# Attention gates and branch products with tokens on the partitions, the merged result turned before the output projection, and memory places handed over by halves

**Profile.** The page is one execution under the profiler, slowest core; times in us unless marked ns, Lnnn a source line. Parts: engine busy times, 40 slices in busy tenths (PEclk is TensorE's granted clock), DMA queues, the critical chain, the costliest instruction groups (busy, mean ns, idle before and its releaser), DMA issues.

```text
span 1104.9 us, 13192 instructions
## 1 busy us (share of the span) xinstructions
PE 1069.0 (97%) x5084; PEld 461.6 (42%) x5084; DVE 278.3 (25%) x653; ACT 167.3 (15%) x355; POOL 22.7 (2%) x45
## 2 busy tenths in 40 slices
PE   9999999999999999999999999999999999999997
PEld 6588885633333333333333333333333333233333
DVE  3076431332222222222222222222222111122212
ACT  2154430210010011001100000000000000000002
POOL 0221100000000000000000000000000000000000
PEclk9999999999999999999999999999999999999999
DMA  9935437899999999999999999999999999999997
GB/s 367 386 129 205 165 152 306 323 417 429 431 429 432 431 432 431 433 431 431 432 431 432 430 432 431 432 431 431 432 429 433 429 432 431 432 431 432 431 425 283
DMA packets 38356, 432.71 MB, mean 392 GB/s; under 512 B 4288, under 2 KB 6720, under 8 KB 12352
## 3 DMA queue, kind: packets, MB, share of 16 engines
q1 hardware_dynamic: 38192, 432.17, 92.6%
q10 hardware_dynamic: 144, 0.26, 0.1%
HBM read 431.36 MB, written 1.05 MB: 391 GB/s over the span
## 4 chain that ended last, share of the span: by engine, by line
PE 67%; DMA 22%; SPq 9%; DVE 1%; issue 0%; ACT 0%; DVEq 0%
PE bank L1098 26%; DMA raw<-in_w_gate_up 22%; PE bank L1121 12%; PE bank L660 8%; SPq L526 5%; PE bank L664 5%; PE bank L687 4%; SPq L529 3%; PE bank L1070 3%; PE bank L1020 3%; PE bank L938 2%; PE bank L1137 1%; PE bank L945 1%; PE bank L740 1%; PE bank L726 1%
## 5 line engine op out<-in xcount | busy, mean ns | idle before, releaser
L1098 PE MATMUL bank<-raw,xT 128*64 128x512 f32 x2048 | 462.0, 597 | 26.8 <-DMA raw<-in_w_gate_up 26.3
L1098 PEld LDWEIGHTS bank<-raw,xT 128*64 128x64 f32 x2048 | 140.1, 137 | 320.7 <-issue 254.9
L1121 PE MATMUL bank<-raw,actT 128*64 128x512 f32 x992 | 225.0, 595 | 0.0
L1121 PEld LDWEIGHTS bank<-raw,actT 128*64 128x64 f32 x992 | 68.7, 137 | 127.4 <-issue 119.0
L1747 DVE TENSOR_SCALAR gated<-cst,posc,gates 128x128 f32<-128x128 f32 x64 | 19.3, 343 | 278.9 <-PE bank L1070 278.9
L1799 DVE TENSOR_TENSOR gub<-bank,bias_gu 128x512 f32<-128x512 f32 x64 | 43.9, 685 | 160.4 <-PE bank L664 160.4
L1806 DVE COPY ev_gu<-bank 128x512 f32<-128x512 f32 x32 | 22.1, 692 | 219.4 <-PE bank L1098 219.4
L1423 ACT COPY ev_gu<-bank 128x512 f32<-128x512 f32 x32 | 18.7, 585 | 375.3 <-PE bank L1098 375.3
L1070 PE MATMUL bank<-ev,gated 64*128 64x512 f32 x248 | 61.6, 615 | 0.0
L660 PE MATMUL bank<-hT,front_raw 128*128 128x256 f32 x256 | 58.6, 382 | 0.0
L1020 PE MATMUL bank<-x_res,onehot 128*64 128x512 f32 x248 | 58.5, 592 | 0.0
(11 more groups left out here) (257 smaller groups left out, 593.0 us busy)
## 6 DMA issues: line engine op xcount, KB each, us to landing
raw<-in_w_gate_up SPq DMA_DIRECT2D x122, 2048.0 KB, 45.2
raw<-in_w_down SPq DMA_DIRECT2D x60, 2048.0 KB, 44.6
raw<-in_w_gate_up SPq DMA_DIRECT2D x11, 1024.0 KB, 7.8
front_raw<-in_w_in SPq DMA_DIRECT2D x5, 2048.0 KB, 23.2
raw<-in_w_down SPq DMA_DIRECT2D x12, 512.0 KB, 19.6
front_raw<-in_w_branch_mla SPq DMA_DIRECT2D x1, 2048.0 KB, 7.8
front_raw<-in_w_branch_dsa SPq DMA_DIRECT2D x1, 2048.0 KB, 7.7
front_raw<-in_w_out SPq DMA_DIRECT2D x1, 2048.0 KB, 10.6
```

The lines of the kernel that those rows point to most:

```text
L1098: mm = pe.matmul(GU[pair][half * SLOTS:(half + 1) * SLOTS, :], xT[:, c, b, :], w[:, at:at + BLK], start=u == 0 and k == 0, stop=last and k ...
L1121: mm = pe.matmul(DN[half * SLOTS:(half + 1) * SLOTS, :], actT[:, c, u, :], w[:, at:at + BLK], start=u == 0 and c == 0, stop=u == DN_UNITS ...
```

**Starting point.**

| what | us |
|---|---|
| median of 3 runs | 1106.72 (1106.64 to 1108.73) |
| the profiled execution's own time | 1106.74 |
| its span | 1104.9 |
| PE busy | 1069.0 (97%) |
| DMA, mean rate over the span | 392 GB/s |
| start of the first expert matmul | 211.77 |

**Computes.**

```python
h = rms_norm(x); z = h @ W_in            # heads' projections and two gates of width 1024
y_a = latent_attention(z)                # 8 heads of 64: 256 x 512
y_b = sparse_attention(z)                # 8 heads of 64: 256 x 512
merged = sigmoid(gate_a) * (y_a @ W_bA) + sigmoid(gate_b) * (y_b @ W_bB)
x = x + merged @ W_out
x = x + moe_ffn(rms_norm(x))             # router, top 4 of 32 experts, clamped SwiGLU
out = rms_norm(x)
```

**Patch.**

- **Gates by tokens.** A gate unit is now taken as 512 channels at once: `hT` of 128 tokens is stationary, the weights move with 512 columns. There are 8 products of 8 matmuls, each cut in two blocks of four, which stand where the 16 blocks stood. ACT copies after every second block, and multiplies by the token's factor in the same instruction. `spread_rstd`, the diagonal and the multiplications on POOL are gone.
- **Branches by tokens.** The branch weights are laid out by column halves on the host: unit n holds columns 512n to 512n+511 of both branches. `branch(n, i, t)` is 4 matmuls with 512 moving columns, and there are 8.
- **A turn.** The merged result has tokens on the partitions, so PE transposes it (`turn_merged`, 8 transposes for each half n) and ACT copies it into `mT`. The projection's first part is split into channel halves, with the second turn between them.
- **Places by half.** SP loads places 9, 10 and 11 in halves of 1 MB as soon as each half's buffers are dead.

```diff
             def gate_block():
...
+                p, part = divmod(g_n, 2)
+                n, t = U_G + p // TT, p % TT
+                if part == 0:
+                    if t == 0:
+                        landed_front(pe, n)
+                    if p >= 2:
+                        pe.wait_ge(g_ok, p - 1)
+                    else:
+                        pe.wait_ge(z_ok, 7 + p)
+                for c in range(4 * part, 4 * part + 4):
+                    mm = pe.matmul(ZB[t][:, :], hT[:, c, t * P:(t + 1) * P], unit3(n)[:, c, :], start=c == 0, stop=c == KC - 1)
+                if part:
+                    mm.then_inc(g_ps, 1)
                 g_n += 1
...
-            spread_rstd()
...
+            def branch(n, i, t):
+                q = 4 * n + 2 * i + t
+                if n:
+                    pe.wait_ge(br_ok, q - 3)
                 o = (mlaT, dsaT)[i]
+                gemm((SB, VB)[i][t][:, :], lambda c: o[:, c, t * P:(t + 1) * P],
+                     lambda c: br_w[n][:, i, c, :], 4).then_inc(br_ps, 1)
+            def turn_merged(n):
+                for t in range(TT):
+                    pe.wait_ge(mg_ok, 2 * n + t + 1)
+                    bank = (TB, SB)[n][t]
+                    for k in range(4):
+                        tr = turned(bank[:, k * P:(k + 1) * P], sg[:, n, t, 0, k * P:(k + 1) * P])
+                    tr.then_inc(mg_ps, 1)
...
-                    if t == 0 and n == 0:
-                        pe.wait_ge(br_ok, 2 * (c + 1))
+                    if n == 0:
+                        pe.wait_ge(merged_ok, 2 * (c // 4) + t + 1)
...
-            project(0, 0)
-            project(1, 0)
+            project(0, 0, range(4))
+            project(1, 0, range(4))
+            turn_merged(1)
+            project(0, 0, range(4, 8))
+            project(1, 0, range(4, 8))
             project(0, 1, range(4))
...
-                act.copy(sgT[:, g_n % KC, g_n // KC, :], ZB[g_n % 2][:, 0:TOKENS]).then_inc(g_ok, 1)
+                if part:
+                    act.wait_ge(g_ps, p + 1)
+                    k, t = divmod(p, TT)
+                    act.activation(sg[:, k % 2, t, k // 2, :], ZB[t][:, :], ACT.Copy, scale=stat[:, t:t + 1]).then_inc(g_ok, 1)
...
+            for n in range(2):
+                for t in range(TT):
+                    act.wait_ge(mg_ps, 2 * n + t + 1)
+                    act.copy(mT[:, 4 * n:4 * n + 4, t * P:(t + 1) * P],
+                             (TB, SB)[n][t][:, :].rearrange("p (c t) -> p c t", c=4)).then_inc(merged_ok, 1)
...
+            for q in range(8):
+                n, i, t = q // 4, q // 2 % 2, q % 2
+                gate_of = sg[:, n, t, i, :]
+                dve.wait_ge(br_ps, q + 1)
+                dve.wait_ge(sig_ok, 2 * n + t + 1)
+                dve.tensor_tensor(gate_of, gate_of, (SB, VB)[i][t][:, :], ALU.mult).then_inc(br_ok, 1)
+                if i:
+                    dve.wait_ge(br_ok, q + 1)
+                    dve.tensor_tensor(sg[:, n, t, 0, :], sg[:, n, t, 0, :], gate_of, ALU.add).then_inc(mg_ok, 1)
...
-            pool.wait_ge(row_ok, 1)
-            for g in range(2 * KC):
-                pool.wait_ge(g_ok, g + 1)
-                gate_of = sgT[:, g % KC, g // KC, :]
-                pool.tensor_tensor(gate_of, gate_of, rstd_row, ALU.mult).then_inc(sg_ok, 1)
```

More of the change, by code:

```diff
@@ L143, in laid_out @@
                                 .reshape(P, UP_Q), ukv[..., 0:NOPE].reshape(P, -1), ukv[..., NOPE:].reshape(P, -1)], axis=1),
-        "w_branch_mla": a["w_branch_mla"],
-        "w_branch_dsa": a["w_branch_dsa"],
+        "w_branch": np.stack([a[k][0].reshape(4, P, 2, BLK).transpose(1, 2, 0, 3) for k in ("w_branch_mla", "w_branch_dsa")],
+                             axis=2).reshape(P, 2, UNIT),
         "w_out": a["w_out"],
@@ L302, in build @@
         x_sq = sem("x_sq")
-        row_ok = sem("row_ok")
-        sg_ok = sem("sg_ok")
+        mg_ok = sem("mg_ok")
+        mg_ps = sem("mg_ps")
+        merged_ok = sem("merged_ok")
         x_rs = sem("x_rs")
@@ L432, in build @@
         up_kv = unit(U_UP)[:, 2 * HEADS * QK:2 * HEADS * QK + HEADS * (NOPE + V_DIM)]
-        br_w = [unit(U_BR + i)[:, 0:4 * D].rearrange("p (c n) -> p c n", c=4) for i in range(2)]
+        br_w = [unit(U_BR + n).rearrange("p (i c n) -> p i c n", i=2, c=4) for n in range(2)]
         def z_weight(n, c):
@@ L454, in used_up @@
             elif n < U_BR:
-                eng.wait_ge(g_ps, 4 * (n - U_G + 1))
+                eng.wait_ge(g_ps, 2 * (n - U_G + 1))
             elif n < U_WO:
-                eng.wait_ge(br_ps, KC)
+                eng.wait_ge(br_ps, 4 * (n - U_BR + 1))
             else:
@@ L461, in build @@
         FRONT_LOADS = [len([n for n in range(FRONT_UNITS) if n % RING == s]) for s in range(SLOTS_W)]
+        MORE = {(U_WO + 1) % RING: 2, ORDER[7]: 1, ORDER[8]: 1, ORDER[11]: 1}
         def arrived(slot):
-            return 16 * (FRONT_LOADS[slot] + (2 if slot == (U_WO + 1) % RING else 0))
+            return 16 * (FRONT_LOADS[slot] + MORE.get(slot, 0))
         def landed_expert(eng, j, place):
@@ L517, in load_front @@
                 elif n < U_WO:
-                    sp.dma_start(br_w[n - U_BR], w_br_v[n - U_BR]).then_inc(done, 16)
+                    sp.dma_start(unit(n), w_branch[:, n - U_BR]).then_inc(done, 16)
                 elif n == U_WO:
@@ L673, in _ @@
             open_clock(7)
[L675 to L680, removed]
             z_n = 0
@@ L917, in _ @@
             pe.wait_ge(s_mx, 12)
-            branch(0, 0)
+            branch(0, 0, 0)
             pair_values(10)
-            branch(0, 1)
+            branch(0, 0, 1)
+            pe.wait_ge(pv_ok, 4)
+            branch(0, 1, 0)
+            branch(0, 1, 1)
             landed_front(pe, U_BR + 1)
[L922 to L927, removed]
+            branch(1, 0, 0)
+            branch(1, 0, 1)
+            pe.wait_ge(pT_ok, 12)
+            turn_merged(0)
+            branch(1, 1, 0)
+            branch(1, 1, 1)
             landed_front(pe, U_WO)
             landed_front(pe, U_WO + 1)
-            pe.wait_ge(g_ok, 16)
-            pe.wait_ge(pT_ok, 12)
+            pe.wait_ge(g_ok, 8)
             def project(t, n, chunks=range(KC)):
                 for c in chunks:
-                    if t == 0 and n == 0:
-                        pe.wait_ge(br_ok, 2 * (c + 1))
+                    if n == 0:
+                        pe.wait_ge(merged_ok, 2 * (c // 4) + t + 1)
                     w = unit3(U_WO)[:, c, :] if n == 0 else last_out[:, :, c, :]
@@ L1359, in _ @@
             out_of(11)
-            for mc in range(0, KC, 2):
-                act.wait_ge(sg_ok, KC + mc + 2)
-                act.activation(sgT[:, mc:mc + 2, :, :], sgT[:, mc:mc + 2, :, :], ACT.Sigmoid).then_inc(sig_ok, 1)
+            act.wait_ge(g_ok, 8)
+            for n in range(2):
+                for t in range(TT):
+                    act.activation(sg[:, n, t, :, :], sg[:, n, t, :, :], ACT.Sigmoid).then_inc(sig_ok, 1)
+            for n in range(2):
+                for t in range(TT):
+                    act.wait_ge(mg_ps, 2 * n + t + 1)
+                    act.copy(mT[:, 4 * n:4 * n + 4, t * P:(t + 1) * P],
+                             (TB, SB)[n][t][:, :].rearrange("p (c t) -> p c t", c=4)).then_inc(merged_ok, 1)
             def x1T_out(j, t, c0, n, bank):
```

59 lines of the change are left out of this document (17 added, 42 removed).

**Effect.** The kernel needs nearly the same time, 0.14% more.

The changed kernel takes 1108.46 us (median of 20 runs, 1107.57 to 1109.23), the kernel before 1106.85 (20 runs, 1105.76 to 1109.21). The ratio is 1.0014 with an interval of [1.0008, 1.0021]: 1.6 us slower, between 0.9 and 2.3. The forecast was 1107.6, 0.9 us more than before, with a range of 1106.2 to 1109.4. The profiled execution of the changed kernel took 1108.71 us, its span 1106.8.

What follows compares the result with a forecast made beforehand. PE bounds the front stage, the DMA the end, and PE's arrival at the experts sets the DMA's start. Terms -0.45 - 0.48 - 0.20 + 1.76 + 0.25 = +0.9 us on 1106.72 gave 1107.6 us, range 1106.2 to 1109.4.

Steps and rivals of the forecast that it cites:

- PE's front at face value: Front stage: PE's arrival at the experts sets the DMA's start, so PE's gain or loss there is the whole kernel's.
- The fourth rival: Experts: the 0.9 us loss vanishes in PE's lead over the DMA, giving 1106.7; chance 0.08.
- spread_rstd, -0.45: PE's front stage: removing spread_rstd's two matmuls from the chain saves 0.45 us.
- Gates, -0.48: Gate blocks on PE: 16 blocks of 3.46 us become 16 of 3.43, saving 0.48 us.
- Branch products, -0.20: Branches on PE: 64 matmuls of 256 columns become 32 of 512, saving 0.20 us.
- Sixteen transposes, +1.76: Turning the merged result on PE: 16 transposes at 0.110 us each add 1.76 us.
- The hand-over, +0.25: Behind the second turn: PE waits for ACT's copy of the first four transposes, about 0.25 us, bounds 0 and 1.3.
- ACT's copies, POOL, the halves, 0 each: Front stage: wider gate copies on ACT, POOL's dropped multiplications and loads by half each change the time by 0.
- The third rival: End of the front stage: loads bind there and halves save 2.4 us, giving 1105.2; chance 0.05.
- the first (wider copy): Attention batches: ACT's wider gate copy gets on the path, 1.9 us more, giving 1109.5; chance 0.10, with the longer hand-over.

Runs made afterwards that it cites:

- the pair: Changed kernel with spread_rstd's two matmuls put back on PE, their result unread: 1109.29 us, ratio 1.0022 to the kernel before.
- the kernel with four turns: Changed kernel with every transpose of the merged result issued four times, same result: 1113.11 us, ratio 1.0066 to the kernel before.
- The early turn: Changed kernel with the second turn of the merged result ahead of the projection's second group of four matmuls: 1108.13 us, ratio 1.0015 to the kernel before.
- before with spread_rstd moved: Kernel before, with spread_rstd's two matmuls and DVE's row copy moved into PE's wait ahead of the first turn of probabilities: 1107.2 us, ratio 1.0.
- after again: The changed kernel profiled and timed once more, nothing edited: 1108.91 us, ratio 1.0021 to the kernel before.

**Why the prediction was right, and where its terms were off.**

**The claim that carries it, PE's front at face value, held.** The table shows it over 18.5 us of shift in both directions. The fourth rival (the loss vanishes in PE's lead) would have had T - E fall as E grew; it did not, and the waits for weights are 40 with 26.0 us in sum, where before had 40 with 26.3. The mechanism agrees with the prediction's: the DMA pauses before PE frees the first place, in all eleven profiles (66 GB/s or less in the last full quarter of a microsecond ahead of that issue), also with 13.74 us less ahead of it. But the pause is only some half a microsecond long, and the loads just ahead of it are paced by PE as well, so the pause by itself is not what the one-for-one rests on.

**The terms**, each from the chain:

- *spread_rstd, -0.45:* the row of 0.45 is gone and comes back with the pair. But in the one profile t0 did not come earlier: before 19.85 + 0.45 + 13.73 = 34.03 us of PE, after 33.96, begun 0.08 later. The first matmuls ran 0.38 slower in after, and how fast they run differs between executions of one kernel too (below). The first and last of before's three rows:

```profile
4.59 19.85 PE bank L687 x64
...
24.89 13.73 PE bank L687 x32
```

- *Gates, -0.48:* a block went from 3.46 to 3.44, so 16 x 0.02 = -0.32, and -0.30 is what the other terms leave of E - t0. Mis-sized by 0.18, since I took the projection's 3.43 for the block.
- *Branch products, -0.20:* from 143.08 to 172.64 are 29.56 us, and 28.84 before. Less one turn (0.87) that is -0.15.
- *Sixteen transposes, +1.76:* 2 x 0.87 = 1.74. The Trainium skill, "TensorE: Matmul & The Clock Gate", Part 4 (PE-mode transpose), gives 275 ns for one; 32 in a row at 0.109 each show that the duration is no price where they follow one another.
- *The hand-over, +0.25:* this is the term that was too small. The two projections take 18.55 us (172.64 to 191.19), 17.17 before: +1.38. Of it 0.87 is the turn, 0.24 the wait that was forecast, and 0.27 the longer projection behind the wait (10.57 for 24 records against 10.30 in the kernel with four turns), by my reading its first weight load. The prediction had such loads elsewhere (the 3.65 against 3.46 of a block) and left out this one, so the hand-over cost 0.51, twice the forecast. The early turn, which loses both, saves 0.51.
- *ACT's copies, POOL, the halves, 0 each:* all three held. The third rival (halves pay) and the first (wider copy) fall by their own experiments.

From t0 to E the sum of the prediction is +1.33 (the +0.9 without spread_rstd's -0.45, rounded), and the profiles have +1.80: 0.26 more in the hand-over with its open load, 0.18 in the gates, 0.05 in the branches, 0.02 less in the transposes. With the -0.45 it makes +1.35 where +0.9 was forecast, half as much again; the runs say +1.6 (0.9 to 2.3), and the same kernel run again +2.3 by its ratio (1.3 to 3.3). The forecast lies at the lower end of the first and under the second; the 1.35 lies in both. "Within 0.2%" was the likeliest case and is what came, but it would have come as well with terms off by half a microsecond more.

**What the prediction's own checks said.** It wanted the first expert matmul at 212.7 and found 213.57; branches and projections 1.8 longer, and found 0.72 + 1.38 = 2.10; one new wait of 0.1 to 0.4, and found 0.24; a pause of the DMA, and late items at 29.1, and found both. The first of these checks is off by 0.9, of which 0.47 is in the terms above, and 0.45 is spread_rstd's, which the later start and the slower first matmuls of that one execution hid. For the same reason the product of 512 columns did not end 0.45 earlier, as the prediction wanted.

What stays open: the runs' difference of +1.6 agrees with the +1.35 of the terms, but its interval is too wide to confirm them one by one. The terms between t0 and E rest on E - t0, which repeats to 0.01. The -0.45 rests on the row of 0.45 that goes and comes; no time shows it.

**What to carry to other kernels.**

Where one stage is bound by PE and the next by the DMA, look for the pause of the DMA between them, and at what releases the loads just ahead of it. Here all of them waited for PE, every microsecond of the first stage counted in full, and the finer loads within it counted nothing. Look at the length of the pause too: here it was half a microsecond, and loads that came later by more than that would bind. An operand turned on PE cost 0.109 us a transpose here, and behind the last one the wait for the copy and what I take for a weight load that nothing covers; one more product between the turn and its reader gave back 0.51 us here. A change of one or two microseconds is read from a stretch between two marks in the chain, since the run's time has more jitter than that.

**What the hardware showed that I had not expected.**

**The first matmuls run at the lower clock for a different time in each execution.** t0 lies between 37.80 and 40.93 us in the eleven profiles, though the work ahead of it differs by 0.45 at most. The chain gives the stretch ahead of t0 as 33.12 us at the least and 35.51 at the most among the profiles with no pair in it (with the pair put back, 35.98). Durations of the first matmuls of line 687 in the first 8 us (ns, min/median/max); in the kernel with four turns, whose stretch is 33.13:

```profile
L687 PE MATMUL bank<-front_raw,hT x8: 592/592/685, 4.7 to 7.8; 128*128 128x512 f32 x8
```

in after:

```profile
L687 PE MATMUL bank<-front_raw,hT x6: 592/592/1192, 4.7 to 7.7; 128*128 128x512 f32 x6
```

in before with spread_rstd moved, the 35.51:

```profile
L687 PE MATMUL bank<-front_raw,hT x4: 1061/1062/1192, 5.0 to 7.7; 128*128 128x512 f32 x4
```

In the first, eight records start in 3.1 us, in the last only four in 2.7: about 0.44 against 0.9 us each, a ratio of two, which is that of the clock's two levels, 2.4 and 1.2 GHz. In the last a record of 1061 still stands between 8 and 10 us, and from 10 us on all are at 592. PE did only 14 short matmuls ahead of this, from 1 us on, in all of them. The column of the granted clock reads 1.00 in these stretches all the same, so the slow start shows in durations alone, and that it is the clock is read from them. What decides its length was not tried. It mostly goes with the time at which the first of these matmuls starts: at 4.69 and 4.73 us the stretch is 33.12 and 33.13, at 4.96 to 5.13 without its pair 34.86 to 35.53; but after, which starts at 4.67, has 33.96. One kernel gave both 33.96 and 34.86 (after and after again), so a difference of 0.38 between before and after needs no cause in the change. It hides most of the 0.45 of spread_rstd in their two profiles.

**A product on DVE took longer beside one on POOL.** Before, at 100 us, DVE's timeline, then POOL's:

```profile
100.23 0.71 DVE L1613 TENSOR_TENSOR allow<-allow,cst 128x128 f32<-128x128 f32 x1
```

```profile
100.07 0.73 POOL L1940 TENSOR_TENSOR sgT<-sgT,sq 128x256 f32<-128x256 f32 x1 [3.17 <-ACT sgT L1276]
```

and after, where POOL has nothing there:

```profile
100.13 0.29 DVE L1633 TENSOR_TENSOR allow<-allow,cst 128x128 f32<-128x128 f32 x1
```

The same instruction takes 0.71 us beside POOL's product and 0.29 without it. It runs once more, near 74 us, with the same two durations, and there too POOL multiplies beside it in before (73.09 to 75.28) and not in after. The Trainium skill, "SBUF — State Buffer", Terms (shared port pair), says that the two engines lock it exclusively and the loser is blocked; these rows agree. It lay beside PE's work, and PE's one wait for DVE between 40 and 216 us is 0.8 in both kernels, so it cost the kernel nothing.
